# Expert down weights as pairs of neighbouring rows in a partition, with every second column in the transposes

### What is the reference?

```python
def hier_moe(h, w_group, b_group, w_router, b_router, w_gate, w_up, w_down):
    ...
    out = jnp.zeros_like(t)
    for e in range(N_EXPERTS):
        he = jax.nn.silu(t @ w_gate[e]) * (t @ w_up[e])
        out = out + combine[:, e:e + 1] * (he @ w_down[e])
    return out.reshape(Bn, S, D)
```

### Which lines change?

The down load puts rows 2p and 2p+1 of an expert's down weights into partition p, where it put rows p and 128+p. The two transposes read the even and the odd columns of `hid`, where they read its first and its second half, so that column and row match again. Nothing else is changed.

```diff
         def load_down(eng, e, r, done=None):
             done = done or down_in[r // 2]
-            eng.dma_start(w_down[r], w_e_down[0, bass.ds(e, 1)].rearrange("o (f p) d -> p (o f) d", p=P)).then_inc(done, 16)
+            eng.dma_start(w_down[r], w_e_down[0, bass.ds(e, 1)].rearrange("o (p f) d -> p (o f) d", p=P)).then_inc(done, 16)
...
             for f in range(FC):
-                ins = pe.transpose(up[:, P * f:P * f + P], hid[:, P * f:P * f + P], ident)
+                ins = pe.transpose(up[:, P * f:P * f + P], hid[:, f:D_EXPERT:FC], ident)
             ins.then_inc(S["hturn_done"], 1)
```

### What does the profiler show before the change?

One profiled execution on the slowest core, in us unless ns is written; L12 is line 12 of the kernel. 1 busy time (PEld: TensorE's weight loads), 2 busy tenths in 40 slices (PEclk: granted clock), 3 DMA queues, 4 the chain that ended last, 5 costly groups with the idle time before them and its releaser, 6 DMA issues.

```text
span 592.9 us, 7453 instructions
## 1 busy us (share of the span) xinstructions
PE 569.6 (96%) x2874; PEld 347.4 (59%) x2874; DVE 140.7 (24%) x521; ACT 122.1 (21%) x311; POOL 38.1 (6%) x39
## 2 busy tenths in 40 slices
PE   4999999999999999999999998999999999997995
PEld 4875488578757888888887457533333333332441
DVE  2440102234432121000111146221321112220222
ACT  4101112426553221501000125011111111110111
POOL 0012601000100000000033000000000000000000
PEclk9999999999999999999999999899999999998998
DMA  9949434343033321334499915799999999999982
GB/s 273 288 169 357 143 131 143 141 143 121 22 142 141 143 95 60 131 141 143 155 403 336 421 65 194 284 373 416 416 416 416 417 416 417 417 415 416 417 353 75
DMA packets 45555, 150.67 MB, mean 254 GB/s; under 512 B 6301, under 2 KB 8781, under 8 KB 37197
## 3 DMA queue, kind: packets, MB, share of 16 engines
q1 hardware_dynamic: 44736, 149.26, 65.3%
q10 hardware_dynamic: 780, 0.89, 0.4%
HBM read 149.09 MB, written 1.05 MB: 253 GB/s over the span
## 4 chain that ended last, share of the span: by engine, by line
PE 86%; SPq 6%; DMA 5%; DVE 1%; issue 0%; ACT 0%; DVEq 0%; ACTq 0%
PE piece L1506 28%; PE piece L1487 9%; PE piece L1529 7%; PE sum_ps L466 6%; SPq L418 5%; PE score L466 5%; PE piece L1564 5%; DMA gates<-in_w_e_up_dram 4%; PE score L533 3%; PE piece L551 3%; PE outT_ps L533 3%; PE score L477 3%; SPq L427 1%; PE sum_ps L477 1%; PE turn_ps L1414 1%; PE score L1400 1%
## 5 line engine op out<-in xcount | busy, mean ns | idle before, releaser
L1506 PE MATMUL piece<-mid,stream 128*128 128x256 f32 x768 | 170.5, 380 | 0.3 <-DVE st L982 0.3
L1506 PEld LDWEIGHTS piece<-mid,stream 128*128 128x128 f32 x768 | 144.5, 190 | 22.1 <-issue 3.1
L1487 PE MATMUL piece<-stream,mid 128*128 128x512 f32 x128 | 57.1, 595 | 0.0
L1529 PE MATMUL piece<-mid,stream 128*128 128x256 f32 x192 | 41.6, 379 | 0.0
L466 PE MATMUL sum_ps<-early,work 128*64 128x512 f32 x80 | 36.8, 614 | 3.6 <-DMA gates<-in_w_e_up_dram 3.1
L1529 PEld LDWEIGHTS piece<-mid,stream 128*128 128x128 f32 x192 | 36.5, 190 | 5.0
L1487 PEld LDWEIGHTS piece<-stream,mid 128*128 128x128 f32 x128 | 23.7, 190 | 26.4 <-issue 26.3
L551 PE MATMUL piece<-work 64*128 64x512 f32 x60 | 29.7, 615 | 0.3 <-ACT work L542 0.3
L466 PE MATMUL score<-early,work 128*64 128x512 f32 x64 | 28.3, 595 | 0.0
L456 DVE COPY work<-stream 128x256 f32 x64 | 14.4, 289 | 38.6 <-issue 31.0
L466 PE MATMUL sum_ps<-gates,work 128*64 128x512 f32 x48 | 22.6, 627 | 0.0
(11 more groups left out here) (275 smaller groups left out, 798.2 us busy)
## 6 DMA issues: line engine op xcount, KB each, us to landing
stream<-in_w_in_dram SPq DMA_DIRECT2D x15, 2048.0 KB, 8.3
early<-in_w_e_gate_dram SPq DMA_DIRECT2D x11, 1024.0 KB, 13.9
early<-in_w_e_up_dram SPq DMA_DIRECT2D x11, 1024.0 KB, 18.1
early<-in_w_e_down_dram SPq DMA_DIRECT2D x11, 1024.0 KB, 20.3
mid<-in_w_e_down_dram SPq DMA_DIRECT2D x10, 1024.0 KB, 22.1
expert<-in_w_e_gate_dram SPq DMA_DIRECT2D x6, 1024.0 KB, 15.0
expert<-in_w_e_up_dram SPq DMA_DIRECT2D x6, 1024.0 KB, 18.4
expert<-in_w_e_down_dram SPq DMA_DIRECT2D x6, 1024.0 KB, 20.5
```

The costliest lines, as they stand in the source:

```text
L1487: ins = pe.matmul(ps[:, :], hT[:, k, P * n:P * n + P], w[:, k, :], start=(k == 0), stop=(k == KD - 1))
L1506: ins = pe.matmul(ps[:, SEQ * half:SEQ * half + SEQ], w[:, k, P * ch:P * ch + P], hT[:, k, :], start=(k == 0), stop=(k == KD - 1))
L1529: ins = pe.matmul(piece_ps[i % 2][:, SEQ * half:SEQ * half + SEQ], w[:, k, P * ch:P * ch + P], branchT[:, BRANCH_ORDER[j // 4], k, :], sta ...
```

### How long did it take before?

| what | value |
|---|---|
| median of 3 runs | 594.76 us (593.75 to 595.04) |
| profiled execution: its time, its span | 594.84 us, 592.9 us |
| TensorE matmul busy in the span | 569.6 us (96%) |
| DMA share and rate, 390 to 570 us | 1.01 to 1.02, 414 to 419 GB/s |
| TensorE's waits for a DMA, 385 to 593 us | 3.1 us once (L466, gates buffer), 1.2 us once (L466, early buffer) |
| L466 matmul, median and longest | 592 ns and 1116 ns into sum_ps, 592 ns and 643 ns into score |
| down loads (L427), issue to landing, median | 22.1 us |

### What happened to the run time?

The kernel needs nearly the same time, 0.39% less.

The changed kernel takes 593.05 us (median of 8 executions, 591.41 to 593.94), the kernel before beside it 595.35 us. The ratio is 0.9961 with a 95% interval of 0.9946 to 0.9977: 2.3 us faster, between 1.4 and 3.2. A second set of 11 executions gave 593.40 against 595.61 us, ratio 0.9958 (0.9943 to 0.9973). The profiled execution took 593.94 us with a span of 592.0 us; it is the longest of the eight. The ratios here are the measured ones; they can differ from the quotient of the two medians beside them by up to 0.0013.

The account below looks back on a forecast made before the run. The end was taken as set by the weight transfer landing at 538 us plus TensorE's last passes. 594.8 - 1.3 (stream) - 0.9 (wait's clock) + 0.2 (transposes) gave about 592.7 us, range 590.6 to 594.9.

Parts of the forecast that it names:

- Stream time saved: Expert passes: down loads in 8 KB packets, 2.7% cheaper per byte over 48 us of transfer, save 1.3 to 1.8 us.
- The working behind that term: Stretches at 409 GB/s (nearly only 4 KB packets) and 418 (8 KB about four fifths of bytes) make 8 KB 2.7% cheaper.
- The clock that comes back: Pass starting at 538 us: the wait shrinks to about 1.5 us and part of 1.4 us of slow clock returns, 0.9 us.
- the landing of weights at 538 us: Expert passes: TensorE's longer wait, 3.1 us, ends with this weight transfer, which plus TensorE's last passes sets the end.
- The strided transposes: Stride-two weight loads cost at most 0.1 us a pass, hidden before 538 us; four passes behind it, up to 0.3 us.
- The feared outcome, 596.3 us: Packet size buys nothing and strided transposes cost 0.1 us in each of 16 passes on TensorE's path; slower 0.08.

### Why was the prediction right, and where it was off?

Main cause. The kernel is 2.3 us faster because the expert weights, whose stream has the DMA engines busy all through the expert passes, arrive in fewer and larger packets: 416 GB/s with down weights in 4 KB packets, 420 with 8 KB, 408 with 2 KB. The last up weights, on which the last pass waits, land 1.4 us earlier (181.0 against 179.6 us after the first transposes, the first with TensorE's clock kept up by spare matmuls). And TensorE's wait in pass 13 (the fourteenth of 16) became short enough, 1.6 us where it was 3.1, that its clock, which fell to half there before, stays at 1.00. With that clock kept up by three spare matmuls in both kernels, the new load alone was 1.0 us faster; the spare matmuls alone made the kernel before 1.0 and 1.3 us faster. That it is the size was shown twice. The same two neighbouring rows in a partition, sent as 4 KB packets, gave 416 GB/s and a ratio of 1.0024 (1.0009 to 1.0040) to the kernel before; packets of 2 KB gave 597.70 us against 595.46.

- The forecast was 592.7 us, in a range of 590.6 to 594.9; measured were 593.05 and 593.40 us. The direction and the order of size held.
- Stream time saved, put at 1.3 to 1.8 us, with 1.3 in the sum: it held at its low end. At equal clock (both kernels with three spare matmuls in pass 13's wait) the new load was 1.0 us faster by the medians and 1.3 us in the traces. With the new load alone, without spare matmuls, the stretch from the first down-side transposes to the result fell from 200.03 to 198.42 us, but in that execution the clock stayed up as well. From the rates, a packet costs 8 to 9 ns of a DMA engine; 2,830 fewer of them between 392 and 568 us (12,967 before, 10,137 after) are about 1.5 us. The Trainium skill, in "DMA: Bandwidth & Descriptors", section "Why small descriptors are slow (HBM only)", gives each packet a fixed overhead of about three cycles, and each descriptor pair 32 bytes to carry. The direction agrees with 408, 416 and 420 GB/s; what the 8 to 9 ns are made of no run here shows.
- The working behind that term was wrong, and its size luck. It priced 8 KB packets at 2.7% less per byte from two stretches of 10 us, 409 and 418 GB/s, and took the slower one for nearly all 4 KB packets. By the counts of that stretch (870 packets, 63 under 512 B, 680 under 8 KB) these were 617 of 870 packets and 62% of the bytes; with that share against a fifth in the other stretch, the same two rates give about 5%, or 2.4 us. And most of the gap was not packet size: after the change, with all weights in 8 KB packets, the same two stretches moved 419 and 426 GB/s, and before it other stretches of 10 us between 392 and 562 us moved 413 to 421. The two errors nearly cancel. The long stretch, 400 to 538 us, gives 1.2 us for the 48 us of 4 KB packets, 2.5%.
- The clock that comes back, put at 0.9 us: the mechanism was right, and the size is near: three spare matmuls in the old kernel's wait gave 1.0 and 1.3 us in two comparisons of medians, and 1.4 us among the executions that are alike ahead of the expert passes. Its limit was not seen: before, TensorE came to the second half of the last pass at about 568.9 us, only some 0.5 us behind the last up weights, so that most of what the clock gives back can turn into a wait for them. With three spare matmuls in the old kernel such a wait of 0.9 us appeared, and its trace gained 0.15 us to the adding of the result and 0.8 us to the end of the span. So what the clock is worth lies between 0.15 and 1.4 us by how it is measured, and stays open within that.
- The end was said to hang on the landing of weights at 538 us, for which pass 13 waits. This is the step that failed in part: behind it there was a second transfer, the last up load, nearly as late. In the profile after, the chain runs through it (26.55 us of transfer, then L477 at 568.13 us).
- The strided transposes, put at up to 0.1 us for a pass and 0.2 us in the sum: they take 0.07 us for a pass, and no cost of theirs shows in the time. With the clock kept up, the new load took 593.62 us with contiguous and 593.40 us (no spare matmuls) with strided transposes; the stretch from the first transposes to the adding of the result is 198.39 us in both. All but the last two pairs lie ahead of the landing that the end waits for; these two should cost 0.14 us, which would not stand out of the noise.
- What the prediction didn't have: the clock was safer with the dearer transposes. The new load with the old transposes waited 3.0 us in pass 13, had a low mean clock (0.992 or less) in four of twelve executions, and took 593.24 us against 595.09, ratio 0.9975; the full change never fell below 0.995 in 19. Of the 1.4 us between the two waits, 0.6 us are TensorE coming later (147.1 against 146.5 us after its first transposes) and 0.8 us an earlier landing of just these weights, for which the traces gave no reason; the last landing is the same in both. No difference between these two kernels is shown, the intervals overlap.
- The feared outcome, 596.3 us, needed a packet size worth nothing and transposes on the path in each pass. The new load alone was faster than the kernel before (ratio 0.9975, interval 0.9955 to 0.9994), so the first half, a packet size worth nothing, was absent. The strided transposes under the old load took 595.21 against 595.09 us, with a ratio of 1.0015 (0.9996 to 1.0033) and 0.7 us more in the trace; that holds both no cost and the 1.1 us of all 16 passes. Under the new load they cost nothing that shows.

### What carries over to other kernels?

Where the DMA engines are busy all the time and an engine waits for what they bring, count packets as well as bytes: here each packet cost 8 to 9 ns of an engine, so that going from 4 to 8 KB for a third of the bytes was worth 1% of the stream. Read such a price from a long stretch: single stretches of 10 us differed by 2% with the same kernel. The order of a contraction is free, so neighbouring rows can go into one partition for the price of a strided read on an engine that waits anyway. Before a saved wait is counted, look for the next transfer behind it, and look at how much of the wait is left: with the new load alone it stayed at 3.0 us, and in four of its twelve executions the mean clock was low all the same (0.991 or 0.992).

### What did the runs show of the hardware that was not expected?

The spread between executions of one kernel has a cause in the records that the change doesn't touch. TensorE idles ahead of the first expert pass, at about 370 us, and in some executions its clock falls there, in others not. Granted clock in the kernel before, and with the new load alone (stretch us, its length, PE busy us and instructions, PEclk, DMA share, GB/s):

```profile
370.00:372.00 2.00, 1.40 (x8) 0.58 0.87 360
372.00:374.00 2.00, 2.00 (x14) 0.56 0.28 119
```

```profile
370.00:372.00 2.00, 1.60 (x16) 1.00 0.96 401
372.00:374.00 2.00, 2.00 (x22) 1.00 0.17 66
```

The idle time was the same: the first matmul of the expert passes (L477), its instruction, its tiles and the idle time ahead of it, in the kernel before and then with the new load alone:

```profile
370.60 0.66 PE L477 MATMUL score<-expert,work 128*64 128x256 f32 x1 [2.18 <-DVE work L456]
```

```profile
370.40 0.40 PE L477 MATMUL score<-expert,work 128*64 128x256 f32 x1 [2.19 <-DVE work L456]
```

From there to the first transposes of hidden values (L503) it took 15.3 us in the three traces without the fall and 16.8 to 17.0 us in those with it, so the fall costs 1.5 to 1.7 us. The first L503 began at 385.6 to 385.7 us in the three and at 387.5 to 388.6 us in the others; what the fall does not explain of this, 0.2 to 1.3 us, was there before 370 us, and its cause stays open. The mean clock of an execution hints at where it fell: it was 0.994 and 0.995 in the two traces (4 KB packets, no spare matmuls) in which the clock fell in pass 13 alone, and 0.991 in that of the kernel before, where it fell in both places. Of 28 executions of the kernel before, 20 had 0.992 or less and a median of 596.08 us, and 8 had 0.994 or 0.995 and 593.61 us. No length of a wait decides alone: 2.2 us of idle time brought the clock down at 370 us in some traces and not in others, 3.0 us in pass 13 left it up in one, 3.1 us brought it down to 0.50 in another, and after 1.6 us there the mean clock was never under 0.995 in 19 executions.

A weight load for a transpose that reads every second float32 took 207 ns, more than one that reads every eighth (193 ns, L1537, at 342 us of the kernel before), and 142 ns when contiguous. The 207 and the 142 ns are of the same line in the same passes; the 193 ns are of another stage, so whether the smaller stride is really the dearer is not shown. The Trainium skill, in "SBUF — State Buffer", section "Door 1: The DMA port swizzle", says that reads which hit the same 16-byte line at least twice keep full bandwidth, and puts the stride that is free at 4 for float32; for these weight loads the measurement decides otherwise, 65 ns more with a stride of two.
